# A seven-slot ring shared by raw weights and low parts, and feed-forward loops written out, in a hybrid diffusion trunk

## Chip, cores and metric

One core of one Trainium2 chip. The metric is the device time of one execution in microseconds (us); the kernel before has a median of 1847.39 us over three runs (1846.86 to 1849.39).

## What is computed

Two post-norm layers over 512 tokens (256 latent, 256 context; in the last sub-layers only the 256 latent ones), model width 1024, all in float32. Each layer is a half-step SwiGLU feed-forward, a token mixer, and another half-step SwiGLU; every sub-layer has its own shift, scale and gate, which come out of one long matrix-vector product with `ada_w`. Cut to what matters here:

```python
def ffn_sublayer(z, mm, slot, w1, w2, g, b):
    y = MACARON_WEIGHT * swiglu(mod_input(z, mm, slot), w1, w2)   # silu(h @ w1a) * (h @ w1b) @ w2
    return gated_post_norm(z, y, mm, slot, g, b)                  # layer_norm(alpha z + gate y)

for i in range(DEPTH):                                            # DEPTH = 2, FFN_HIDDEN = 2816
    m  = (silu(c)     @ ada_w[i] + ada_b[i])                      # 9 x 1024 modulation values
    mc = (silu(c_ctx) @ ada_w[i] + ada_b[i])
    h, hc = ffn_sublayer(h, m, 0, ...), ffn_sublayer(hc, mc, 0, ...)
    y, yc = even_mixer(...) if i % 2 == 0 else odd_mixer(...)     # Hyena + GLA; grouped attention
    h, hc = gated_post_norm(h, y, ...), gated_post_norm(hc, yc, ...)
    h = ffn_sublayer(h, m, 2, ...)                                # hc too while a later layer needs it
```

## The kernel before

**Products in three parts.** Features lie on the partitions, tokens on the free axis. Every float32 product is made of three matmuls in the type fp32r (`split_product`, L1415 to L1419): high part of the weight by high part of the input, low part of the weight by high part of the input, high part of the weight by low part of the input.

**Units.** The weights are cut into 357 units, numbered n = 0 to 356 in the order in which TensorE uses them. A unit has up to 1024 columns of 128 partitions (512 KB). Four engines pass a unit on: SyncE loads it (`load_unit`, L447, into `raw[:, n % 4]`); ScalarE casts it to its high part (`split_hi`, L583, into `w_hi[:, n % 4]`); VectorE subtracts (`split_lo`, L859, into `w_lo[:, n % 4]`); TensorE uses it (24 matmuls for a unit of w1) and counts `w_used` up. The load of unit n waits until the low part of unit n-4 is made, the cast of unit n until TensorE is through with unit n-4.

**A feed-forward.** There are four, `ffn(0)` to `ffn(3)`, each in two halves. A half has 11 steps, a step being two units of w1 (gate and up) that yield one chunk of the hidden layer, and then 8 outputs of two units of w2 each. In step j ScalarE takes Silu of the first bank (L646) and casts the hidden chunk (L650); VectorE multiplies the second bank into it (`tmp_b`, L1037, which counts `hraw_ready` up) and subtracts for its low part (L1040). Between these each of them splits the units n0+2j+4 and n0+2j+5, where n0 is the first unit of the half. The results of w1 go round four PSUM banks: TensorE begins unit n0+4 when `hraw_ready` says that the banks of units n0 and n0+1 were read. In the first half of a feed-forward the first four units are worked side by side (`first_four`, L1488), because the input arrives chunk by chunk from the layer norm; all four end within the last 24 matmuls. In the second half they are worked one after the other.

**Loops.** Steps 2 to 7 of a half are a hardware loop of three turns of two steps on SyncE, ScalarE and VectorE, and units 4 to 19 one of four turns of four units on TensorE.

**The ada work.** The modulation of the next sub-layers is made by VectorE beside the feed-forwards: in five of the eight halves (both of `ffn(0)` and `ffn(1)`, the first of `ffn(2)`) 16 pieces of `ada_w` (768 KB each) are loaded by SyncE into two buffers and multiplied into `acc` (`add_ada`, L871 to L885), two instructions for a piece, one in the half of `ffn(2)`. The first piece of a half also waits until GpSimd has set `acc` to zero (L536). Steps 0 to 12 of a half (the last two are outputs of w2) take 1, 1, 1, 2, 1, 2, 1, 2, 1, 1, 1, 1, 1 pieces. In steps 0 and 1 the piece comes at the end of the step:

```python
for j in range(2):
    hidden_step(n0 + 2 * j, m0 + j, j)
    if a:
        add_ada(a, *ADA_FIRST[j], used + j, 16 * (ada_loads(a, 1 - j) + 1))
```

In the later ones the first piece lies between the low part of unit n+4 and `tmp_b` of the step (`between`), a second one at the end.

**Around the feed-forwards.** Six layer norms (`normalise`, `layer_norm`, `apply_ln`) run through VectorE, ScalarE and TensorE in turn; on VectorE up to two low parts of the next units lie between the diagonal of 1/std (L990) and the centring (L1001). At the start SyncE loads the ada rows of slot 0, then the first four units, then x (`hz`, 2 MB).

Of the kernel before, what the change touches and what calls it, by code (L numbers as in the profile page):

```python
# [7 lines left out]
ALU = mybir.AluOpType  # L8
# [7 lines left out]
P = 128  # L16
# [33 lines left out]
RING = 4  # L50
# [40 lines left out]
ADA_FIRST = ((6, 0, 1), (6, 1, 0))  # L91
ADA_BODY = ((0, 1, 1), (0, 0, 0), (3, 0, 0))
ADA_LAST = ((7, 0, 1), (7, 1, 0), (3, 1, 1), (4, 1, 0), (5, 1, 1))
# [8 lines left out]
def ada_loads(a, buf):  # L102

    return 0 if a == 0 else KC // 2 + (9, 7)[buf] * (a - 1)
# [144 lines left out]
def hybrid_trunk(nc, x_t, par_d, w1_d, w2_d, ada_d, ew_d, ev_d, eo_d, ow_d, ov_d, oo_d, gu_d,  # L249
# [4 lines left out]
    with ExitStack() as ctx:  # L254
# [139 lines left out]
        def unit_source(n, i=0):  # L394

            kind, at, cols = plan.units[n]
            if kind == "w1":
                layer, f, j, g = at
                return w1_d[layer, f, j + 2 * i, g]
# [33 lines left out]
        def hidden(t, j, i, nt):  # L433

            if isinstance(i, int):
                return t[:, j, 0:nt]
            return t[:, bass.ds(j + 2 * i, 1), 0:nt].rearrange("p a t -> p (a t)")

# [5 lines left out]
        def _(sp):  # L444
            pos = [0]

            def load_unit(n, i=0):  # L447
                cols = plan.units[n][2]
                if n >= RING:
                    sp.wait_ge(s["lo_ready"], n - RING + 1 + 4 * i)  # L450
                sp.dma_start(raw[:, n % RING, 0:cols], unit_source(n, i)).then_inc(raw_in[n % RING], 16)
# [6 lines left out]
            def load_ada(a, k, half, buf, after, i=0):  # L458

                if a is None:  # L460
                    return
                if after is not None:
                    sp.wait_ge(s["ada_used"], after)
# [16 lines left out]
            load_to(RING)  # L480
            sp.dma_start(hz[:], x_t).then_inc(s["x_in"], 16)
            for fi, (_, _, _, _, adas) in enumerate(FFNS):
                for half in range(2):
                    a = ADA_ORDER.index(adas[half]) if adas[half] else None
                    n0, _ = plan.base[("w1", fi, half)]
                    used = ada_before(a) if a else 0
                    if a:
                        sp.wait_ge(s["ada_turned"], turned_before(a))
                        if a == 1:
                            sp.wait_ge(s["ada_product"], KC)  # L490
                        if a == 3:
                            sp.wait_ge(s["gla_out"], GH)
                    for j in range(2):
                        load_to(n0 + 6 + 2 * j)
                        load_ada(a, *ADA_FIRST[j], None)
                    with sp.Fori(0, 3) as i:
                        for jj in range(2):
                            load_unit(n0 + 8 + 2 * jj, i)
                            load_unit(n0 + 9 + 2 * jj, i)

                            for x in ((0, 1), (2,))[jj]:
                                load_ada(a, *ADA_BODY[x], used + (1, 2, 4)[x] + 3 * i, i)
                    pos[0] = n0 + 20
                    for x, piece in enumerate(ADA_LAST):
                        load_to(n0 + 22 + 2 * max(x - 1, 0))

                        load_ada(a, *piece, used + (9, 11, 12, 13, 14)[x])
                    load_to(n0 + 22 + 2 * KC + 2)
# [62 lines left out]
        def _(act):  # L571
# [67 lines left out]
            def ffn(fi):  # L639
                nt = FFNS[fi][3]  # L640

                def hidden_step(n, m, j, i=0):


                    act.wait_ge(s["w_used"], n + 1 + 4 * i)
                    A.activation(tmp_a[:, m % 2, 0:nt], jbank(j0 + n - n0)[:, 0:nt], ACT.Silu)\  # L646
                        .then_inc(s["silu_ready"], 1)
                    split_hi(n + 4, i)
                    act.wait_ge(s["hraw_ready"], m + 1 + 2 * i)
                    A.copy(hidden(h_hi, j, i, nt), tmp_b[:, m % 2, 0:nt]).then_inc(s["hhi_ready"], 1)  # L650
                    split_hi(n + 5, i)

                for half in range(2):
                    n0, j0 = plan.base[("w1", fi, half)]
                    m0 = (2 * fi + half) * HH
                    split_to(n0 + 4)
                    for j in range(2):
                        hidden_step(n0 + 2 * j, m0 + j, j)
                    with act.Fori(0, 3) as i:
                        for j in (2, 3):  # L660
                            hidden_step(n0 + 2 * j, m0 + j, j, i)
                    for j in range(8, HH):
                        hidden_step(n0 + 2 * j, m0 + j, j)
                    pos[0] = n0 + 26
# [6 lines left out]
            def hyena_filter():  # L671
# [8 lines left out]
                for i in range(4):  # L680
# [4 lines left out]
                    if i == 1:  # L685
                        split_to(RING)
# [162 lines left out]
        def _(dve):  # L849
# [1128 lines left out]
```

## Time and profile before

| | before |
|---|---|
| median of 3 runs | 1847.39 us (1846.86 to 1849.39) |
| profiled execution, first to last instruction (span) | 1844.1 us |
| PE busy | 1753.3 us, 95% of the span |
| DVE busy | 1216.7 us, 66% |
| ACT busy | 644.7 us, 35% |
| DMA | 249.60 MB, 135 GB/s over the span |
| mean granted TensorE clock | 0.968 |

The profiled execution is told by its span alone; the median of the runs is 3.3 us longer, which is what lies around the span. PE is TensorE, DVE VectorE, ACT ScalarE, POOL GpSimd, SP SyncE. A matmul is shown longer than the distance between two starts, since matmuls overlap, so the distance between starts tells more than the busy time does. A clock of 1.00 is 2.4 GHz, 0.50 is 1.2 GHz.

### The profile page before, as it was taken

Reading aid. Unit: us, or ns where it says so; the run is one execution under the profiler, and the core shown is the slowest. Engines: PE = TensorE matmul, PEld = TensorE weight load, DVE = VectorE, ACT = ScalarE, POOL = GpSimd, SP = SyncE. Lnnn points to the kernel's source line nnn. Section 1 sums busy time; section 2 is a strip of 40 time slices with the busy share of each in tenths; the row PEclk is TensorE's granted clock in tenths of the full one; section 3 lists DMA queues with packets and bytes.
Section 4 is the critical chain, followed back from the end, with each engine's and each line's share of the span. In section 5 each row is a group of like instructions: output and inputs, shape, how many; then the busy total and the mean of one; then the engine's idle time right before and its main releaser. Section 6 shows DMA issues by size and latency. Waiting matters only on the chain.

```text
span 1844.1 us, 23284 instructions
## 1 busy us (share of the span) xinstructions
PE 1753.3 (95%) x8904; PEld 1467.1 (80%) x8904; DVE 1216.7 (66%) x1591; ACT 644.7 (35%) x969; POOL 97.4 (5%) x60
## 2 busy tenths in 40 slices
PE   5899999998999899999999998999999989989997
PEld 4588888886778687788888876888888867789996
DVE  8778767877384637787768797655433565675556
ACT  1432223224463113632222226222222362564443
POOL 1100010010000002100100020000000200010001
PEclk9999999998999969999999998999999989989998
DMA  7645444633233003355445523653332322145653
GB/s 252 237 139 216 152 159 161 219 113 107 85 103 114 12 1 97 107 195 190 139 130 215 180 99 114 232 183 109 109 97 69 109 84 72 41 139 169 206 164 93
DMA packets 67735, 249.60 MB, mean 135 GB/s; under 512 B 7668, under 2 KB 8853, under 8 KB 66374
## 3 DMA queue, kind: packets, MB, share of 16 engines
q1 hardware_dynamic: 65832, 245.45, 39.9%
q0 software_dynamic: 448, 1.57, 0.2%
q10 hardware_dynamic: 1374, 1.48, 0.2%
q8 instruction: 52, 0.85, 0.2%
q14 instruction: 29, 0.24, 0.0%
HBM read 247.43 MB, written 1.05 MB: 135 GB/s over the span
## 4 chain that ended last, share of the span: by engine, by line
PE 58%; DVE 4%; ACT 2%; issue 1%; ACTq 0%; DVEq 0%
PE bank L1417 17%; PE bank L1418 17%; PE bank L1419 17%; PE bank L1728 2%; PE bank L1500 1%; PE bank L1478 1%; DVE w_lo L863 1%; PE bank L1820 1%; ACT tmp_b L611 1%; PE bank L1504 1%; ACT hz L620 0%; DVE state L1264 0%; PE bank L1811 0%; DVE mods L923 0%; DVE stat L1354 0%
## 5 line engine op out<-in xcount | busy, mean ns | idle before, releaser
L1417 PE MATMUL bank<-a_hi,w_hi 128*128 128x512 f32 (+1 forms) x1640 | 593.2, 362 | 6.2 <-DVE w_lo L863 1.7
L1418 PE MATMUL bank<-a_hi,w_lo 128*128 128x512 f32 (+1 forms) x1640 | 591.9, 361 | 0.0
L1419 PE MATMUL bank<-a_lo,w_hi 128*128 128x512 f32 (+1 forms) x1640 | 591.8, 361 | 0.0
L863 DVE TENSOR_TENSOR w_lo<-raw,w_hi 128x1024 fp32r<-128x1024 f32 (+2 forms) x357 | 399.3, 1134 | 166.8 <-ACT w_hi L589 162.5
L589 ACT CAST w_hi<-raw 128x1024 fp32r<-128x1024 f32 (+2 forms) x357 | 338.5, 951 | 320.7 <-PE bank L1419 294.7
L1417 PEld LDWEIGHTS bank<-a_hi,w_hi 128*128 128x128 f32 x1640 | 310.5, 189 | 56.3 <-issue 3.2
L1419 PEld LDWEIGHTS bank<-a_lo,w_hi 128*128 128x128 f32 x1640 | 310.3, 189 | 46.8
L1418 PEld LDWEIGHTS bank<-a_hi,w_lo 128*128 128x128 f32 x1640 | 310.4, 189 | 46.6
L883 DVE SCALAR_TENSOR_TENSOR acc<-ada,scol,acc 128x1536 f32<-128x1536 f32 x144 | 257.8, 1827 | 19.7 <-DMA ada<-in_dram 19.5
L1417 PE MATMUL bank<-h_hi,w_hi 128*128 128x512 f32 (+1 forms) x704 | 255.8, 363 | 0.0
L1419 PE MATMUL bank<-h_lo,w_hi 128*128 128x512 f32 (+1 forms) x704 | 255.3, 363 | 0.0
L1418 PE MATMUL bank<-h_hi,w_lo 128*128 128x512 f32 (+1 forms) x704 | 255.2, 363 | 0.0
L650 ACT CAST h_hi<-tmp_b 128x512 f32 (+3 forms) x88 | 49.9, 567 | 392.7 <-DVE tmp_b L1037 392.7
L962 DVE SCALAR_TENSOR_TENSOR hz<-bank,acol,hz 128x256 f32<-128x256 f32 x136 | 60.6, 479 | 147.5 <-PE bank L1419 147.5
L1417 PEld LDWEIGHTS bank<-h_hi,w_hi 128*128 128x128 f32 x704 | 132.9, 189 | 20.8
L1419 PEld LDWEIGHTS bank<-h_lo,w_hi 128*128 128x128 f32 x704 | 132.9, 189 | 20.7
L1418 PEld LDWEIGHTS bank<-h_hi,w_lo 128*128 128x128 f32 x704 | 132.9, 189 | 20.4
L531 POOL TENSOR_TENSOR sum<-sum,sq 128x512 f32<-128x512 f32 (+1 forms) x36 | 58.9, 1637 | 1189.8 <-ACT sq L636 1189.8
L1040 DVE TENSOR_TENSOR h_lo<-tmp_b,h_hi 128x512 f32 (+3 forms) x88 | 55.1, 626 | 67.2 <-ACT h_hi L650 67.2
L646 ACT ACTIVATE tmp_a<-bank 128x512 f32<-128x512 f32 (+1 forms) x88 | 47.7, 542 | 127.5 <-PE bank L1419 127.2
L1037 DVE TENSOR_TENSOR tmp_b<-tmp_a,bank 128x512 f32<-128x512 f32 (+1 forms) x88 | 54.3, 617 | 55.5 <-PE bank L1419 55.4
L1500 PE MATMUL bank<-a_hi,w_hi 128*128 128x512 f32 (+1 forms) x144 | 57.9, 407 | 18.3 <-ACT a_hi L611 18.3
(241 smaller groups left out, 1406.4 us busy)
## 6 DMA issues: line engine op xcount, KB each, us to landing
raw<-in_dram SPq DMA_DIRECT2D x229, 512.0 KB, 4.2
ada<-in_dram SPq DMA_DIRECT2D x80, 768.0 KB, 4.7
raw<-in_dram SPq DMA_DIRECT2D x64, 384.0 KB, 3.1
raw<-in_dram SPq DMA_DIRECT2D x64, 320.0 KB, 3.3
ada<-in_dram SPq DMA_DIRECT2D x8, 1024.0 KB, 7.4
ada<-in_dram SPq DMA_DIRECT2D x8, 512.0 KB, 7.7
hz<-in_dram SPq DMA_DIRECT2D x1, 2048.0 KB, 14.4
window<-in_dram SPq DMA_DIRECT2D x1, 1024.0 KB, 11.2
```

Of the source, the lines that this page charges most:

```text
L531: g.tensor_tensor(sum2[:, 0:nt], sum2[:, 0:nt], sq[:, c % 2, 0:nt], ALU.add).then_inc(s["s2_added"], 1)
L589: A.copy(w_hi[:, n % RING, 0:cols], raw[:, n % RING, 0:cols]).then_inc(s["hi_ready"], 1)
L650: A.copy(hidden(h_hi, j, i, nt), tmp_b[:, m % 2, 0:nt]).then_inc(s["hhi_ready"], 1)
L863: V.tensor_tensor(w_lo[:, n % RING, 0:cols], raw[:, n % RING, 0:cols], w_hi[:, n % RING, 0:cols].bitcast(F32), ALU.subtract).then_inc(s["l ...
L883: ins = V.scalar_tensor_tensor(acc[:, w, cols], ada[:, buf, :], scalar, acc[:, w, cols], ALU.mult, ALU.add)
L962: ins = V.scalar_tensor_tensor(hz[:, c, cols], jbank(j)[:, cols], acol[:, n, w, 2, c:c + 1], hz[:, c, cols], ALU.mult, ALU.add)
L1037: V.tensor_tensor(tmp_b[:, m % 2, 0:nt], tmp_a[:, m % 2, 0:nt], jbank(j0 + n - n0 + 1)[:, 0:nt], ALU.mult).then_inc(s["hraw_ready"], 1)
L1040: V.tensor_tensor(hidden(h_lo, j, i, nt), tmp_b[:, m % 2, 0:nt], hidden(h_hi, j, i, nt).bitcast(F32), ALU.subtract).then_inc(s["h_ready"], 1)
L1417: pe.matmul(dst, w_at(0), x_at(0), start=first, stop=False)
L1418: pe.matmul(dst, w_at(1), x_at(0), start=False, stop=False)
L1419: return pe.matmul(dst, w_at(0), x_at(1), start=False, stop=last)
L1500: pe.matmul(jbank(j0 + u)[:, 0:nts[u]], w_tile(n0 + u, k)(part), tokens(A_IN, k, nts[u])(0), start=(k == part == 0), stop=False)
```

## The change

- `raw` and `w_lo` become one memory of seven slots. Unit n is loaded into slot n mod 7; its low part is written into slot (n-1) mod 7, where the raw weights of unit n-1 were. `w_hi` gets five slots. Together that is the same twelve slots of memory.
- The load of unit n now waits until TensorE is through with unit n-6; the cast of unit n until it is through with unit n-5. Before the start six units are loaded instead of four, ahead of x. VectorE and ScalarE still split four units ahead (`AHEAD`).
- `split_lo` waits for the end of the low part before it (`lo_ready`).
- The hardware loops are gone on all four engines; every step is written out.
- The ada pieces keep their number for each step (`ADA_AT`), but every step places them in one way: the first between the low part of unit n+4 and `tmp_b`, a second at the end of the step. The pieces take turns in the two buffers; SyncE loads piece p when piece p-2 is used, after the unit loads of its step.

```diff
-RING = 4
+RING = 7
+HI_RING = 5
+AHEAD = 4
+ADA_AT = (1, 1, 1, 2, 1, 2, 1, 2, 1, 1, 1, 1, 1)
...
+        RAW = top[0]
         raw = put("raw", [P, RING, UCOL])
-        w_hi = put("w_hi", [P, RING, UCOL], F32R)
-        w_lo = put("w_lo", [P, RING, UCOL], F32R)
+        w_lo = put("w_lo", [P, RING, UCOL], F32R, at=RAW)
+        w_hi = put("w_hi", [P, HI_RING, UCOL], F32R)
...
-            def load_unit(n, i=0):
+            def load_unit(n):
                 cols = plan.units[n][2]
-                if n >= RING:
-                    sp.wait_ge(s["lo_ready"], n - RING + 1 + 4 * i)
+                if n >= RING - 1:
+                    sp.wait_ge(s["w_used"], n - RING + 2)
...
-            load_to(RING)
+            load_to(RING - 1)
             sp.dma_start(hz[:], x_t).then_inc(s["x_in"], 16)
...
+                    for step in range(STEPS):
+                        load_to(n0 + 2 * step + RING - 1)
+                        if a and step == 0:
...
+                            load_ada(a, 0)
+                            load_ada(a, 1)
+                        if a:
+                            for p in range(2, PIECES):
+                                if steps[p - 2] == step - 1:
+                                    load_ada(a, p)
...
-                if n >= RING:
-                    act.wait_ge(s["w_used"], n - RING + 1 + 4 * i)
-                A.copy(w_hi[:, n % RING, 0:cols], raw[:, n % RING, 0:cols]).then_inc(s["hi_ready"], 1)
+                if n >= HI_RING:
+                    act.wait_ge(s["w_used"], n - HI_RING + 1)
+                A.copy(w_hi[:, n % HI_RING, 0:cols], raw[:, n % RING, 0:cols]).then_inc(s["hi_ready"], 1)
...
-            def split_lo(n, i=0):
+            def split_lo(n):
 
                 cols = plan.units[n][2]
-                dve.wait_ge(s["hi_ready"], n + 1 + 4 * i)
-                V.tensor_tensor(w_lo[:, n % RING, 0:cols], raw[:, n % RING, 0:cols],
-                                w_hi[:, n % RING, 0:cols].bitcast(F32), ALU.subtract).then_inc(s["lo_ready"], 1)
+                dve.wait_ge(s["hi_ready"], n + 1)
+                if n >= 1:
+                    dve.wait_ge(s["lo_ready"], n)
+                V.tensor_tensor(w_lo[:, (n - 1) % RING, 0:cols], raw[:, n % RING, 0:cols],
+                                w_hi[:, n % HI_RING, 0:cols].bitcast(F32), ALU.subtract).then_inc(s["lo_ready"], 1)
...
-                def hidden_step(n, m, j, i=0, between=None):
-
-
-                    split_lo(n + 4, i)
-                    if between:
-                        between()
-                    dve.wait_ge(s["silu_ready"], m + 1 + 2 * i)
-                    dve.wait_ge(s["w_used"], n + 2 + 4 * i)
+                def hidden_step(n, m, j, pieces):
+
+                    split_lo(n + AHEAD)
+                    for p in pieces[:1]:
+                        add_ada(a, p)
+                    dve.wait_ge(s["silu_ready"], m + 1)
+                    dve.wait_ge(s["w_used"], n + 2)
                     V.tensor_tensor(tmp_b[:, m % 2, 0:nt], tmp_a[:, m % 2, 0:nt], jbank(j0 + n - n0 + 1)[:, 0:nt],
                                     ALU.mult).then_inc(s["hraw_ready"], 1)
...
+                    split_lo(n + AHEAD + 1)
+                    for p in pieces[1:]:
+                        add_ada(a, p)
...
-                    for j in range(2):
-                        hidden_step(n0 + 2 * j, m0 + j, j)
-                        if a:
-                            add_ada(a, *ADA_FIRST[j], used + j, 16 * (ada_loads(a, 1 - j) + 1))
-                    with dve.Fori(0, 3) as i:
-                        for j in (2, 3):
-                            hidden_step(n0 + 2 * j, m0 + j, j, i, (lambda: body_piece(j - 2, i)) if a else None)
-                        if a:
-                            body_piece(2, i)
+                    for j in range(HH):
+                        hidden_step(n0 + 2 * j, m0 + j, j, pieces(j))
...
-                return lambda part: (w_hi, w_lo)[part][:, n % RING, k * width:(k + 1) * width]
+                return lambda part: (w_hi[:, n % HI_RING], w_lo[:, (n - 1) % RING])[part][:, k * width:(k + 1) * width]
...
-                    with pe.Fori(0, 4) as i:
-                        for u in range(4, 8):
-                            if u % 2 == 0:
-                                pe.wait_ge(s["hraw_ready"], m0 + u // 2 - 1 + 2 * i)
-                            project(n0 + u, j0 + u, nt, i)
-                    for u in (20, 21):
+                    for u in range(4, 2 * HH):
                         bank_read(pe, j0 + u)
                         project(n0 + u, j0 + u, nt)
```

## Rows read from the trace of the kernel before

**Rows 1.** Windows inside feed-forwards: width, busy of PE, PEld, DVE, ACT, POOL; clock, DMA.

```profile
251.00:432.00 181.00, 181.00 (x813) 149.38 (x811) 136.50 (x139) 50.80 (x66) 11.31 (x6) 1.00 0.48 166
...
1648.00:1827.00 179.00, 178.63 (x1488) 178.64 (x1489) 104.78 (x137) 80.39 (x121) 6.89 (x6) 1.00 0.56 171
```

**Rows 2.** What PE waited for: us in total, times, longest.

```profile
PE bank L1728 <- DVE state L1264: 2.7, 1, 2.7
...
PE bank L1417 <- DVE w_lo L863: 1.7, 3, 0.7
```

**Rows 3.** Timeline of PE across a loop turn in ffn(0): start, us, instruction.

```profile
123.16 0.39 PE L1419 MATMUL bank<-a_lo,w_hi 128*128 128x512 f32 x1
...
123.38 0.39 PE L1417 MATMUL bank<-a_hi,w_hi 128*128 128x512 f32 x1
```

**Rows 4.** Timeline, ffn(0), first half, step 0 on DVE; unit n0+4 on PE.

```profile
100.52 0.68 DVE L1037 TENSOR_TENSOR tmp_b<-tmp_a,bank 128x512 f32<-128x512 f32 x1
...
101.62 0.39 PE L1417 MATMUL bank<-a_hi,w_hi 128*128 128x512 f32 x1
```

**Rows 5.** Timeline, ffn(0): the first ada piece, at the end of step 0.

```profile
103.99 3.54 DVE L883 SCALAR_TENSOR_TENSOR acc<-ada,scol,acc 128x1536 f32<-128x1536 f32 x2
```

**Rows 6.** Timeline, ffn(1), first half, step 0; unit n0+4 on PE.

```profile
758.10 5.24 POOL L536 MEMSET acc<- 128x6144 f32 x1 [31.48 <-DVE a_lo L1013]
...
762.18 0.68 DVE L1037 TENSOR_TENSOR tmp_b<-tmp_a,bank 128x512 f32<-128x512 f32 x1
...
763.35 0.39 PE L1417 MATMUL bank<-a_hi,w_hi 128*128 128x512 f32 x1
```

**Rows 7.** Timeline, ffn(2), first half, step 0, unit n0+4 and the ada piece.

```profile
1141.37 0.68 DVE L1037 TENSOR_TENSOR tmp_b<-tmp_a,bank 128x512 f32<-128x512 f32 x1
...
1142.54 0.39 PE L1417 MATMUL bank<-a_hi,w_hi 128*128 128x512 f32 x1
...
1144.84 1.81 DVE L883 SCALAR_TENSOR_TENSOR acc<-ada,scol,acc 128x1536 f32<-128x1536 f32 x1
```

**Rows 8.** Timeline, ffn(0), second half, step 0 on DVE.

```profile
271.10 0.69 DVE L1037 TENSOR_TENSOR tmp_b<-tmp_a,bank 128x512 f32<-128x512 f32 x1 [2.72 <-PE bank L1419]
```

**Rows 9.** Timeline, ffn(3), step 0 and unit n0+4 on PE.

```profile
1647.82 0.41 DVE L1037 TENSOR_TENSOR tmp_b<-tmp_a,bank 128x256 f32<-128x256 f32 x1
...
1648.37 0.38 PE L1417 MATMUL bank<-a_hi,w_hi 128*128 128x256 f32 x1 [1.54 <-DVE tmp_b L1037]
```

**Rows 10.** Windows, columns as in Rows 1, at waits and falls of the clock.

```profile
600.12:603.53 3.41, 1.76 (x4) 0.87 (x5) 0.91 (x1) 1.59 (x4) 0.00 (x0) 1.00 0.41 118
...
654.73:661.00 6.27, 5.77 (x35) 5.80 (x36) 0.36 (x2) 0.00 (x0) 0.00 (x0) 0.50 0.00 0
...
740.06:743.48 3.42, 3.42 (x9) 2.67 (x9) 2.33 (x4) 3.35 (x7) 0.00 (x0) 0.50 0.44 176
```

**Rows 11.** Chain of waits: eight matmuls at the lower clock and at the full one.

```profile
739.86 3.58 PE bank L1500 x8
...
747.19 1.81 PE bank L1500 x8
```

**Rows 12.** Timeline of DVE: L907 waits for L906; two low parts don't wait for each other.

```profile
61.89 2.31 DVE L906 STREAM_TRANSPOSE ada<-acc 128x2048 f32<-128x2048 f32 x1 [0.29 <-PE bank L1460]
64.23 2.29 DVE L907 TENSOR_REDUCE turned<-ada 128x64 f32<-128x2048 f32 x1
...
447.89 2.36 DVE L863 TENSOR_TENSOR w_lo<-raw,w_hi 128x1024 fp32r<-128x1024 f32 x2
```

**Rows 13.** The page, part 6: DMA issues, KB, us to landing.

```profile
raw<-in_dram SPq DMA_DIRECT2D x229, 512.0 KB, 4.2
...
hz<-in_dram SPq DMA_DIRECT2D x1, 2048.0 KB, 14.4
```

**Rows 14.** Timeline of the start: issue of x on SP, first use of x on ACT.

```profile
53.72 0.46 SPq L481 DMA_DIRECT2D hz<-in_dram  x1
...
76.92 1.09 ACT L611 ACTIVATE a_hi<-hz,acol 128x256 fp32r<-128x256 f32 x2 [3.25 <-DVE acol L931]
```

More of the change, by code:

```diff
@@ L86, with ada_steps @@
 SUB_OF_FFN = (0, 2, 3, 5)
-ADA_FIRST = ((6, 0, 1), (6, 1, 0))
-ADA_BODY = ((0, 1, 1), (0, 0, 0), (3, 0, 0))
-ADA_LAST = ((7, 0, 1), (7, 1, 0), (3, 1, 1), (4, 1, 0), (5, 1, 1))
+STEPS = HH + 2
+ADA_AT = (1, 1, 1, 2, 1, 2, 1, 2, 1, 1, 1, 1, 1)
+def ada_steps():
+    return [step for step, n in enumerate(ADA_AT) for _ in range(n)]
 ADA0_COLS = 2 * D
@@ L102, in ada_loads @@
 def ada_loads(a, buf):
-    return 0 if a == 0 else KC // 2 + (9, 7)[buf] * (a - 1)
+    return 0 if a == 0 else KC // 2 + PIECES // 2 * (a - 1)
 def turned_before(a):
@@ L398, in unit_source @@
                 layer, f, j, g = at
-                return w1_d[layer, f, j + 2 * i, g]
+                return w1_d[layer, f, j, g]
             if kind == "w2":
@@ L431, in first_unit @@
             return plan.base[(name, 0)][0]
[L433 to L437, printed above, removed]
         block = ctx.enter_context(nc.Block())
@@ L456, in load_to, with load_ada @@
                     pos[0] += 1
[L458 to L463, printed above, removed]
+            def load_ada(a, p):
+                if p >= 2:
+                    sp.wait_ge(s["ada_used"], ada_before(a) + p - 1)
                 layer, slot = ADA_ORDER[a]
-                sp.dma_start(ada[:, buf, :], ada_d[layer, slot, k + i][:, half * ADA_PIECE:(half + 1) * ADA_PIECE])\
-                    .then_inc(ada_in[buf], 16)
+                k, half = divmod(p, 2)
+                sp.dma_start(ada[:, half, :], ada_d[layer, slot, k][:, half * ADA_PIECE:(half + 1) * ADA_PIECE])\
+                    .then_inc(ada_in[half], 16)
             for t, d in ((feats, feats_d), (fw1, fw1_d), (fw2, fw2_d)):
@@ L485, in _ @@
                     n0, _ = plan.base[("w1", fi, half)]
-                    used = ada_before(a) if a else 0
-                    if a:
[L488 to L492, printed above, removed]
-                    for j in range(2):
[L494 to L508, printed above, removed]
+                    steps = ada_steps()
+                    for step in range(STEPS):
+                        load_to(n0 + 2 * step + RING - 1)
+                        if a and step == 0:
+                            sp.wait_ge(s["ada_turned"], turned_before(a))
+                            if a == 1:
+                                sp.wait_ge(s["ada_product"], KC)
+                            if a == 3:
+                                sp.wait_ge(s["gla_out"], GH)
+                            load_ada(a, 0)
[4 more added lines that the diff above has]
+                                    load_ada(a, p)
+                    load_to(n0 + 2 * HH + 2 * KC)
                 if fi == 0 or fi == 2:
@@ L1075, in ffn @@
                         sum_z(SUB_OF_FFN[fi], oc, j1 + oc, half)
-                        if a and oc < 2:
-                            last_piece(3 + oc)
+                        for p in pieces(HH + oc):
+                            add_ada(a, p)
                         if a and 2 <= oc <= 5:
@@ L1427, in _, with unit_split, project @@
             A_IN, H_IN = (a_hi, a_lo), (h_hi, h_lo)
-            def unit_split(n, i=0):
-                pe.wait_ge(s["lo_ready"], n + 1 + 4 * i)
-            def project(n, j, nt, i=0, order=None, each=None):
-                unit_split(n, i)
-                order = order or range(KC)
-                for at, k in enumerate(order):
-                    if each:
-                        each(at, k)
-                    ins = split_product(jbank(j)[:, 0:nt], w_tile(n, k), tokens(A_IN, k, nt), at == 0, at == KC - 1)
+            def unit_split(n):
+                pe.wait_ge(s["lo_ready"], n + 1)
+            def project(n, j, nt):
+                unit_split(n)
+                for k in range(KC):
+                    ins = split_product(jbank(j)[:, 0:nt], w_tile(n, k), tokens(A_IN, k, nt), k == 0, k == KC - 1)
                 ins.then_inc(s["w_used"], 1)
```

77 lines of the change are left out of this document (30 added, 47 removed).

## Prediction

> **What bounds the kernel now.** I began with the windows inside the feed-forwards, since 304 of the 357 units are used there. TensorE is busy for 181.00 of 181.00 us while both VectorE and ScalarE have room, and even with 256 tokens it is busy for 178.63 of 179.00 [rows 1]. Busy time overstates matmuls, so the distance between starts has to be looked at too: eight matmuls of 512 columns take 1.81 us, 0.226 each [rows 11], and the 1488 of 256 columns in the last feed-forward fill 178.63 us at 0.120 each [rows 1]. The reader is to see that TensorE sets the pace there with nothing between its matmuls. The list of waits then says what a better supply of weights could give back: TensorE waited for a low part three times, 1.7 us in all [rows 2]. That is 0.1% of the time. Whatever the ring and the written-out loops improve, they can't return more than that and what a loop turn costs. The question is therefore what the new order can take.
>
> **Loops written out.** Across a turn of TensorE's loop the start distance is 123.38 - 123.16 = 0.22 us [rows 3], the distance inside. There are 4 turns in each of 8 halves; I take 0 for them, with 32 x 0.01 = 0.3 us as the bound of a gain. Turns on VectorE, ScalarE and SyncE lie beside a TensorE that is never short of work, so they are worth 0 as well; that cover is the full matmul queue of [rows 1].
>
> **The ring.** A load was free to start when unit n-4 was split, which happens four units ahead of TensorE; now it starts when TensorE is through with unit n-6. The cast of unit n comes, by its place in ScalarE's order, when TensorE is through with unit n-4. Two units lie between. In w1 with 512 tokens that is 2 x 24 x 0.226 = 10.8 us, in w1 of `ffn(3)` 2 x 24 x 0.12 = 5.8 us, against 4.2 us of landing and 0.5 of issue [rows 13, 14]. In w2 of `ffn(3)` it is (18 + 15) x 0.12 = 4.0 us, so a cast may come 0.7 us late there. The cast and the low part need some 2.3 us, and TensorE wants the unit three units later, at least (15 + 18 + 15) x 0.12 = 5.8 us; 3.5 us of cover are left, less 0.7. Cost 0. The bound above is the 0.7 us once at the entry of each w2 half of `ffn(3)`, 1.4 us, if that cover is gone.
>
> **The start.** Two more units go ahead of x. x was issued at 53.72 and took 14.4 us [rows 13, 14]. Even at x's own pace of 2048 KB in 14.4 us, 1024 KB more would take 7.2 us, and with two more issues at 0.46 x would land at 53.72 + 14.4 + 7.2 + 0.9 = 76.2 us. ScalarE first uses it at 76.92, having waited 3.25 us for VectorE's coefficients [rows 14]. Cost 0, with little left if the slow bound is true.
>
> **The wait for the low part before.** Two low parts in a row take 2.36 us, so the second starts 1.13 us after the first if each lasts 1.23 [rows 12]. An instruction that waits for its forerunner starts 0.03 us after its end (61.89 + 2.31 to 64.23), one without a wait about 0.1 before it [rows 12]. So each low part directly behind another costs some 0.12 us more. On the path that matters are four in a row at the start (3 such places), pairs in the layer norms after `ffn(0)`, `ffn(1)` and `ffn(2)` (3) and one pair in the attention: 7 x 0.12 = 0.8 us.
>
> **The first ada piece.** This is the step that I expect to decide. In step 0 the piece moves from the end to a place ahead of `tmp_b`, and `tmp_b` frees the bank that unit n0+4 needs. In the first half of a feed-forward TensorE ends units n0 to n0+3 together and wants that bank at once.
> - `ffn(0)`: `tmp_b` started at 100.52, lasted 0.68, and TensorE began unit n0+4 at 101.62 [rows 4]: 0.4 us of slack. The piece takes 3.54 us [rows 5]. From the end of `tmp_b` to the matmul that waited for it I read 1648.37 - 1648.23 = 0.14 us [rows 9]. New start: 100.52 + 3.54 + 0.68 + 0.14 = 104.88, later by 3.2 us (0.1 less if the instructions overlap).
> - `ffn(1)`: here the piece has a wait of its own, GpSimd's zeroing of `acc`, 758.10 + 5.24 = 763.34 [rows 6]. VectorE now stands in that wait with `tmp_b` behind it: 763.34 + 3.54 + 0.68 + 0.14 = 767.70 against 763.35, later by 4.3 us. `tmp_b` used to begin at 762.18.
> - `ffn(2)`: one instruction of 1.81 us; 1141.37 + 1.81 + 0.68 + 0.14 = 1144.00 against 1142.54 [rows 7], later by 1.5 us.
> - `ffn(3)` has no pieces: 0. In the second halves VectorE sat idle for 2.72 us before `tmp_b`, which began at 271.10 [rows 8], and TensorE wants the bank two units (10.9 us) after the one it has just ended: 0.
>
> Sum 9.0 us. What is late next: step 1 has one piece. Two low parts (2.4), `tmp_b` and its low part (1.4), a piece (3.5) and the waits for ScalarE between them make some 8.5 us, and TensorE wants `tmp_b` again after 10.9. VectorE gains 2 us on it and keeps ahead afterwards; a step with two pieces takes some 12 us but stands between steps with one. ScalarE's casts and the low parts for n0+5 and n0+6 come behind `tmp_b` as before, 5.4 and 10.9 us before their use. SyncE now waits for piece p-2 ahead of some unit loads, some 8 us into a step, when the next unit is still more than a unit away from its cast. I take 0 beyond the three waits.
>
> **The clock.** A wait of TensorE for 1.83 us or so left the clock at 1.00 (1.76 us busy in the window at 600.12), while the wait of 2.7 us before L1728 ended in a stretch at 0.50 [rows 2, 10]. Eight matmuls took 3.58 us in a stretch at 0.50 [rows 10, 11] and 1.81 at full clock, so a fall costs 1.8 us. The wait of 1.5 us shouldn't bring one, that of 4.3 probably will, that of 3.2 may: 1.8 to 3.6 us, of which I take 2.7, with 0 and 5.4 as ends.
>
> **Sum.** 9.0 + 0.8 + 2.7 = 12.5 us on the profiled execution's span of 1844.1 us, 1856.6. The median of the runs lies 3.3 us above that span: 1847.4 + 12.5 = 1859.9, put at 1860. Its own range: waits 8.5 to 9.5, low parts 0 to 1, clock 0 to 5.4, others -0.3 to 1.4, together 1855.6 to 1864.7.
>
> **Rivals.**
> - *Written-out loops win (faster).* The Trainium skill, page "Runtime: NRT & Kernel Launch", section "Instruction fetch mechanics", says that a taken branch outside the fetched pages stalls the engine for a fetch, and prefers unrolled code. Without that page: if turns cost TensorE something, there are 32. To end over 0.2% below before, they would have to give back 12.5 + 3.7 = 16.2 us, 0.51 us a turn; then 1843.7 us. The row across a turn shows at most 0.01 [rows 3], and the window of 181 us with its turns has no gap. The trace speaks against it. Chance 0.02.
> - *No change that can be told.* The pieces stay hidden, because TensorE or VectorE is not where the trace puts it by those 0.4 us, or something later takes the shift up. Time 1847.4 + 0.8 = 1848.2. Against it stands that the piece is nine times the slack of [rows 4] and that no wait of the layer norm depends on another engine than those shifted. Chance 0.04.
> - *VectorE falls behind for more than one step.* If a two-piece step needs more than 12 us, the debt reaches the bank wait again: 3 such steps in each of 5 halves, 1 us each, 15 us more, 1875. For it: VectorE has 136.50 of 181 us busy [rows 1], with its work bunched. Against: the one-piece steps give back 2 us each. It decides when a pair of steps takes more than 21.8 us. Chance 0.07.
> - *Loads come late.* The shorter look-ahead meets ada pieces of 768 KB and a burst of four loads after `first_four`. If landings grow from 4.2 to 10 us in `ffn(3)` and the mixers, six to eight entries of about 1 us: 1867. Chance 0.05.
> - The forecast has 0.82.
>
> **How the numbers follow.** About 0.2%, 3.7 us, is what a measurement here can tell from no change. Faster comes from the first rival and some noise, 0.02; the same from the second, 0.04; slower is the rest, 0.94. The range 1855 to 1866 holds the forecast's own range and about a fifth of the last two rivals' chance.
>
> **What would show it.** Right: three waits of `PE <- DVE tmp_b` in front of unit n0+4 of `ffn(0)`, `ffn(1)` and `ffn(2)`, about 3, 4 and 1.3 us, each with an ada instruction of VectorE ending just before `tmp_b`; the windows inside the feed-forwards otherwise full; a stretch of lower clock behind one or both of the longer waits; ScalarE's wait for TensorE at the cast smaller. Wrong: no such waits; waits for `w_lo` of over 2 us in all (the ring); a second series of `tmp_b` waits at steps 3, 5 or 7 (VectorE); a first use of x that waits for the DMA (the start).

## The result and the profile after

The changed kernel has a median of 1863.14 us (1861.3 to 1865.07, 4 runs) against 1847.62 (1846.86 to 1849.39, 4 runs) beside it: ratio 1.0078, 95% interval 1.0061 to 1.0095, so 15.5 us slower (11.3 to 17.6). The profiled execution has a span of 1863.0 us against 1844.1, 18.9 more, at a mean granted clock of 0.960 against 0.968.

The page of the changed kernel, parts 1, 3 and 6. TensorE does the same 8904 matmuls in 7.8 us more of busy time; the loads of `raw` take no longer to land than before, x takes 1.1 us longer from its issue [rows 13]; the written-out program shows in the bytes of the instruction queue (0.85 MB before).

```profile
PE 1761.1 (95%) x8904; PEld 1472.2 (79%) x8904; DVE 1218.9 (65%) x1591; ACT 642.8 (35%) x969; POOL 98.8 (5%) x60
...
q8 instruction: 71, 1.16, 0.3%
...
raw<-in_dram SPq DMA_DIRECT2D x229, 512.0 KB, 3.5
...
hz<-in_dram SPq DMA_DIRECT2D x1, 2048.0 KB, 15.5
```

What TensorE waited for (us in total, times, longest), the row that grew, from 1.5 us once, and the one that the ring was to change:

```profile
PE bank L1392 <- DVE tmp_b L1025: 9.8, 4, 4.3
...
PE bank L1392 <- DVE w_lo L854: 1.4, 3, 0.8
```

One of the four waits for `tmp_b` is the old 1.5 us in `ffn(3)` [rows 9]. The other three stand in front of unit n0+4 of `ffn(0)`, `ffn(1)` and `ffn(2)`. Here is the first, in the timeline of step 0 (start, us, instruction, and in brackets the idle time before it): low part, the piece, `tmp_b`, and only then the matmul.

```profile
100.35 1.23 DVE L854 TENSOR_TENSOR w_lo<-raw,w_hi 128x1024 fp32r<-128x1024 f32 x1 [0.97 <-ACT w_hi L584]
...
101.50 3.54 DVE L872 SCALAR_TENSOR_TENSOR acc<-ada,scol,acc 128x1536 f32<-128x1536 f32 x2
...
104.95 0.68 DVE L1025 TENSOR_TENSOR tmp_b<-tmp_a,bank 128x512 f32<-128x512 f32 x1
...
105.69 0.50 PE L1392 MATMUL bank<-a_hi,w_hi 128*128 128x512 f32 x1 [2.92 <-DVE tmp_b L1025]
```

In `ffn(1)` VectorE itself first waits 1.30 us for GpSimd's zeroing:

```profile
766.48 5.24 POOL L531 MEMSET acc<- 128x6144 f32 x1 [32.53 <-DVE a_lo L1002]
...
771.75 3.55 DVE L872 SCALAR_TENSOR_TENSOR acc<-ada,scol,acc 128x1536 f32<-128x1536 f32 x2 [1.30 <-POOL acc L531]
...
775.22 0.68 DVE L1025 TENSOR_TENSOR tmp_b<-tmp_a,bank 128x512 f32<-128x512 f32 x1
...
775.96 0.80 PE L1392 MATMUL bank<-a_hi,w_hi 128*128 128x512 f32 x1 [4.25 <-DVE tmp_b L1025]
```

And in `ffn(2)`, with the single instruction of a half piece:

```profile
1158.48 1.81 DVE L872 SCALAR_TENSOR_TENSOR acc<-ada,scol,acc 128x1536 f32<-128x1536 f32 x1
...
1160.21 0.68 DVE L1025 TENSOR_TENSOR tmp_b<-tmp_a,bank 128x512 f32<-128x512 f32 x1
...
1160.94 0.50 PE L1392 MATMUL bank<-a_hi,w_hi 128*128 128x512 f32 x1 [1.13 <-DVE tmp_b L1025]
```

The bracket is short of the whole loss, since a matmul is shown longer than its share. The matmuls before these three start at 102.39, 771.32 and 1159.42; the distances of 3.30, 4.64 and 1.52 us less the usual 0.23 are losses of 3.1, 4.4 and 1.3 us, 8.8 together.

The windows (width, busy of PE, PEld, DVE, ACT, POOL, granted clock, DMA) behind the first two waits show the lower clock, for 3.41 and for 6.83 us; the third row is part of the layer norm behind `ffn(1)`. The interiors of the feed-forwards are as full as before [rows 1]:

```profile
106.18:109.59 3.41, 3.41 (x10) 2.63 (x9) 2.81 (x3) 2.48 (x4) 0.00 (x0) 0.50 0.92 328
775.19:782.02 6.83, 6.06 (x14) 4.80 (x15) 5.69 (x7) 2.99 (x4) 0.00 (x0) 0.50 0.77 271
1119.94:1140.42 20.48, 12.72 (x32) 8.45 (x33) 13.73 (x34) 9.95 (x18) 0.00 (x0) 0.50 0.21 86
257.00:437.00 180.00, 180.00 (x809) 148.72 (x809) 136.38 (x139) 49.75 (x66) 11.14 (x6) 1.00 0.50 166
1667.00:1846.00 179.00, 178.77 (x1490) 178.77 (x1490) 105.15 (x137) 80.79 (x121) 7.71 (x6) 1.00 0.57 173
```

Following the same matmul in two traces tells where time went. I do it against before, and against the first experiment below (the changed kernel with the pieces of steps 0 and 1 put last), which turned out to be the better control. Each number is the start in the changed kernel less the start in the other, in us:

| matmul | less before | less the control |
|---|---|---|
| at the end of `first_four` of `ffn(0)` | 1.0 | 0.6 |
| middle of `ffn(0)`, behind wait and low clock | 5.8 | 5.4 |
| mixer, at 470 us | 6.7 | 5.8 |
| end of `first_four` of `ffn(1)` | 8.2 | 4.4 |
| middle of `ffn(1)` | 15.5 | 11.7 |
| before n0+4 of `ffn(2)` | 17.1 | 12.3 |
| behind it | 18.5 | 13.7 |
| last one inside `ffn(3)` | 18.9 | 13.9 |

Against the control 13.5 of the 13.9 us arise at the three places: 4.8, 7.3 and 1.4 us. The start, the layer norms and the mixer move the rest by +0.6 to -1.4 at a time, 0.4 in sum. The other 5.0 us against before lie mostly between the middle of `ffn(0)` and `ffn(2)`, outside the feed-forwards, and belong to the executions, not to the change: the control has them too and yet the same median as before. One sign of them is TensorE's wait for the output of the layer norms (`a_hi`), 18.3 us in before, 20.7 in the changed kernel and 21.5 in the control.

### The profile page after: what moved, and what is told of

It is laid out like the page before. It is cut to its first block, busy times and chain, and to the rows that moved or that the text cites. A ratio compares the mean times of both kernels' runs of the same rounds, so it can differ in the third digit from the quotient of the medians.

```text
span 1863.0 us, 22426 instructions
## 1 busy us (share of the span) xinstructions
PE 1761.1 (95%) x8904; PEld 1472.2 (79%) x8904; DVE 1218.9 (65%) x1591; ACT 642.8 (35%) x969; POOL 98.8 (5%) x60
## 4 chain that ended last, share of the span: by engine, by line
PE 56%; DVE 4%; ACT 3%; issue 1%; POOL 0%; ACTq 0%; DVEq 0%
PE bank L1392 17%; PE bank L1394 17%; PE bank L1393 17%; PE bank L1695 1%; ACT tmp_b L606 1%; PE bank L1450 1%; ACT hz L615 1%; PE bank L1472 1%; PE bank L1787 1%; DVE w_lo L854 1%; DVE state L1239 0%; PE bank L1778 0%; DVE stat L1329 0%; DVE mods L912 0%; PE bank L1476 0%
## 5 line engine op out<-in xcount | busy, mean ns | idle before, releaser
L854 DVE TENSOR_TENSOR w_lo<-raw,w_hi 128x1024 fp32r<-128x1024 f32 (+2 forms) x357 | 403.4, 1130 | 218.7 <-ACT w_hi L584 210.8
L1392 PEld LDWEIGHTS bank<-a_hi,w_hi 128*128 128x128 f32 x1640 | 311.5, 190 | 66.1 <-DVE tmp_b L1025 11.3
L644 ACT CAST h_hi<-tmp_b 128x512 fp32r<-128x512 f32 (+1 forms) x88 | 50.0, 568 | 388.8 <-DVE tmp_b L1025 388.8
L1392 PEld LDWEIGHTS bank<-h_hi,w_hi 128*128 128x128 f32 x704 | 132.9, 189 | 20.7
L1393 PEld LDWEIGHTS bank<-h_hi,w_lo 128*128 128x128 f32 x704 | 132.9, 189 | 20.5
L640 ACT ACTIVATE tmp_a<-bank 128x512 f32<-128x512 f32 (+1 forms) x88 | 47.8, 544 | 180.4 <-PE bank L1394 180.3
L1028 DVE TENSOR_TENSOR h_lo<-tmp_b,h_hi 128x512 fp32r<-128x512 f32 (+1 forms) x88 | 55.1, 626 | 55.8 <-ACT h_hi L644 55.8
L1472 PE MATMUL bank<-a_hi,w_hi 128*128 128x512 f32 (+1 forms) x144 | 57.7, 406 | 20.7 <-ACT a_hi L606 20.7
## 6 DMA issues: line engine op xcount, KB each, us to landing
hz<-in_dram SPq DMA_DIRECT2D x1, 2048.0 KB, 15.5
window<-in_dram SPq DMA_DIRECT2D x1, 1024.0 KB, 12.3
```

What stands on the lines that cost most here:

```text
L644: A.copy(h_hi[:, j, 0:nt], tmp_b[:, m % 2, 0:nt]).then_inc(s["hhi_ready"], 1)
L854: V.tensor_tensor(w_lo[:, (n - 1) % RING, 0:cols], raw[:, n % RING, 0:cols], w_hi[:, n % HI_RING, 0:cols].bitcast(F32), ALU.subtract).then ...
L1028: V.tensor_tensor(h_lo[:, j, 0:nt], tmp_b[:, m % 2, 0:nt], h_hi[:, j, 0:nt].bitcast(F32), ALU.subtract).then_inc(s["h_ready"], 1)
L1392: pe.matmul(dst, w_at(0), x_at(0), start=first, stop=False)
L1393: pe.matmul(dst, w_at(1), x_at(0), start=False, stop=False)
L1472: pe.matmul(jbank(j0 + u)[:, 0:nts[u]], w_tile(n0 + u, k)(part), tokens(A_IN, k, nts[u])(0), start=(k == part == 0), stop=False)
```

## Experiments

Medians and ratios are against runs of the kernel before on the same chip, whose medians were 1847.92 (29 runs, 1844.80 to 1852.93) for experiments 1 to 4, 1847.09 (21 runs) for 5, 7, 8 and the first attempt of 9 and 10, and 1850.07 (21 runs) for 6 and the second attempt. Since the medians of before differ by 3 us from group to group, only ratios can be compared across groups.

**1. The changed kernel, with the pieces of steps 0 and 1 behind `tmp_b`.** Ring, written-out loops and own wait stay.

```diff
 split_lo(n + AHEAD)
-for p in pieces[:1]:
+early = 0 if j < 2 else 1
+for p in pieces[:early]:
     add_ada(a, p)
...
-for p in pieces[1:]:
+for p in pieces[early:]:
     add_ada(a, p)
```

> The changed kernel with one thing put back: in steps 0 and 1 of a half the ada piece comes at the end of the step again, behind tmp_b. Ring, written-out loops and the wait for the low part before stay. Theory A (the first piece holds the bank of unit n0+4 back, 8.8 us of waits in the trace after, and the falls of the clock behind them): 1847.6 + 0.8 for the low parts = 1848.4 us, between 1847 and 1850, no wait for tmp_b in ffn(0), ffn(1) and ffn(2). Theory B (the shorter look-ahead of the loads or the wait between low parts costs the rest): 1852 to 1863, and the three waits gone all the same.

Measured: 1847.62 us, ratio 0.9998 (0.9987 to 1.0008), span 1849.1. Of the waits for `tmp_b` only that of `ffn(3)` is left. The whole loss is gone, and the ring, the own wait and the loops together are worth nothing that can be measured: the interval leaves room for -2.4 to +1.5 us.

```profile
PE bank L1393 <- DVE tmp_b L1026: 1.5, 1, 1.5
PE bank L1393 <- DVE w_lo L854: 1.4, 3, 0.7
```

**2. The kernel before, with only the piece of step 0 moved ahead of `tmp_b`.**

```diff
-hidden_step(n0 + 2 * j, m0 + j, j)
-if a:
-    add_ada(a, *ADA_FIRST[j], used + j, 16 * (ada_loads(a, 1 - j) + 1))
+def first(j=j):
+    add_ada(a, *ADA_FIRST[j], used + j, 16 * (ada_loads(a, 1 - j) + 1))
+hidden_step(n0 + 2 * j, m0 + j, j, 0, first if a and j == 0 else None)
+if a and j == 1:
+    first()
```

> The kernel before with one thing of the change: the ada piece of step 0 stands ahead of tmp_b; ring of four, loops as they were. Theory A: waits of 3.1, 4.4 and 1.3 us before unit n0+4 of the first halves, 8.8 us, and 2 to 7 us for falls of the clock: 1858 to 1863 us. Theory B: the waits appear but the time is at most 1856, because the rest of the 15.5 us comes from ring and loops.

Measured: 1862.88 us, ratio 1.0082 (1.0065 to 1.0099), span 1858.6. By the medians this one move makes a loss as large as that of the whole change (1.0078). Its trace places only part of it: the three waits and the lower clock behind them make 9.6 of the 14.5 us between the spans, and 4.7 of the rest arise between the middle of `ffn(0)` and the end of `first_four` in `ffn(1)`, where the control has 3.5 more than before as well. So this trace alone doesn't show that the medians' whole 15 us come from the three places; the comparison with the control does. Its list of waits has the row that grew:

```profile
PE bank L1419 <- DVE tmp_b L1037: 8.7, 4, 3.0
```

Its `ffn(1)` differs from the changed kernel's, though. The timeline:

```profile
765.97 5.24 POOL L536 MEMSET acc<- 128x6144 f32 x1 [32.68 <-DVE a_lo L1013]
...
771.30 3.54 DVE L883 SCALAR_TENSOR_TENSOR acc<-ada,scol,acc 128x1536 f32<-128x1536 f32 x2
...
772.25 0.39 PE L1421 MATMUL bank<-a_lo,w_hi 128*128 128x512 f32 x1
774.76 0.68 DVE L1037 TENSOR_TENSOR tmp_b<-tmp_a,bank 128x512 f32<-128x512 f32 x1
...
775.57 0.49 PE L1419 MATMUL bank<-a_hi,w_hi 128*128 128x512 f32 x1 [2.94 <-DVE tmp_b L1037]
```

TensorE came out of the layer norm with more left to do: its last matmul of `first_four` starts 6.3 us after the zeroing does, against 4.8 in the changed kernel (766.48 to 771.32). The layer norm before it had 17.1 us at the lower clock, in the changed kernel 13.7. The zeroing was over in time, and the wait cost 3.32 - 0.23 = 3.1 us instead of 4.4. Ten of the twelve traces have 4.7 to 5.0 us between the two points; only this one and experiment 1, which also has 17.1 us at the lower clock there, have 6.3. The clock behind it stayed at the full level:

```profile
775.00:782.00 7.00, 6.43 (x28) 5.35 (x29) 4.90 (x7) 4.63 (x7) 0.00 (x0) 1.00 0.31 94
```

**3. The kernel before, with only the loops written out.**

```diff
-with pe.Fori(0, 4) as i:
+for i in range(4):
...
-with dve.Fori(0, 3) as i:      # and the same on ACT and SP
+for i in range(3):
```

> The kernel before with only the hardware loops written out on all four engines. Theory A: no change, 1847.6 us within 1.5 (a turn of TensorE's loop costs at most 0.01 us). The rival that turns cost something: faster by 32 turns x its price, 1840 to 1845. The rival that written-out code costs fetches: slower, 1850 or more.

Measured: 1848.95 us, ratio 1.0002 (0.9991 to 1.0013), span 1843.7. The shift against before stays between -0.3 and -0.6 us from the first feed-forward to the end, so that none of the 32 turns of TensorE's loop gives back anything that the trace can show.

**4. The kernel before, with each low part waiting for the one before it** (outside the loops).

```diff
 dve.wait_ge(s["hi_ready"], n + 1 + 4 * i)
+if isinstance(i, int) and n >= 1:
+    dve.wait_ge(s["lo_ready"], n)
```

> The kernel before with only the wait of each low part for the one before it added (outside the hardware loops, where TensorE never runs short). Theory A: 7 places of 0.12 us on the path, 0.8 us, 1848.4 us. Rival: more than 3 us, if the waits fall on the path more often than at seven places or turn a window of the clock.

Measured: 1848.6 us, ratio 1.0003 (0.9994 to 1.0011). The price is seen in a pair of low parts, 2.36 us before [rows 12]:

```profile
448.63 2.55 DVE L865 TENSOR_TENSOR w_lo<-raw,w_hi 128x1024 fp32r<-128x1024 f32 x2
```

That is 0.19 us for a wait. The changed kernel's pair takes 2.55 too. Inside the loops the wait wasn't added.

**5. and 6. The loss divided.** One kernel leaves the piece ahead in `ffn(0)` and `ffn(2)` and puts it last in `ffn(1)`, the other the reverse.

```diff
+early = 0 if j == 0 and a == 3 else 1          # put last in ffn(1) alone
+early = 0 if j == 0 and a in (1, 5) else 1     # put last in ffn(0) and ffn(2)
```

> The changed kernel with the first ada piece at the end of step 0 in ffn(1) alone; ffn(0) and ffn(2) keep it ahead of tmp_b. Theory A: 4.4 us of wait and the fall of the clock behind it (3 us in the trace after) are gone: 1863.1 - 7.4 = 1855.7 us, between 1854 and 1859. If the zeroing of acc is not part of the wait, the gain is as in ffn(0), 3.1 us of wait and up to 1.8 of clock: 1858 to 1860.

> The changed kernel with the first ada piece at the end of step 0 in ffn(0) and ffn(2), ahead of tmp_b in ffn(1) alone: the complement of the run with ffn(1) alone put back. If the three waits add up, what this run is above before and what its complement is above before (9.6 us) make the 15.5 us of the change: 1847.1 + 5.9 = 1853 us; 4.4 us of wait and 0 to 3 us at the lower clock, so 1851.5 to 1855. If they don't add up (a later place takes part of a shift up), it is 1856 or more.

Measured: with `ffn(0)` and `ffn(2)` ahead 1856.74 us, ratio 1.0051 (1.0031 to 1.007); with `ffn(1)` alone ahead 1855.8, ratio 1.0036 (1.0023 to 1.005). 0.51 + 0.36 = 0.87%, within the interval of the whole (0.61 to 0.95%), so the places add up. The second lies 5.7 us above before, as expected, though its time is above the range given, since before was slower in its group. Both kernels also show a longer wait for a low part in the mixer, near 538 us: 2.0 us against 0.4 in experiment 1 and in the changed kernel, and 0.7 in before. The 3.41 us at the lower clock that the others have near 510 us stand behind it. Together that is worth 1.6 us of shift against experiment 1, in both, and is not explained. Their waits for `tmp_b`, in this order:

```profile
PE bank L1393 <- DVE tmp_b L1026: 5.5, 3, 2.9
```

```profile
PE bank L1393 <- DVE tmp_b L1026: 5.6, 2, 4.1
```

**7. The changed kernel, with two pieces ahead in step 0.**

```diff
-ADA_AT = (1, 1, 1, 2, 1, 2, 1, 2, 1, 1, 1, 1, 1)
+ADA_AT = (2, 1, 1, 1, 1, 2, 1, 2, 1, 1, 1, 1, 1)
...
-for p in pieces[:1]:
+early = 2 if j == 0 else 1
+for p in pieces[:early]:
```

> The changed kernel with the suspected cost doubled: two ada pieces ahead of tmp_b in step 0 (step 3 has one instead of two, so the number is the same). Theory A: 3.5, 3.5 and 1.8 us more wait in ffn(0), ffn(1) and ffn(2), 8.8 us, and up to 4 us more at the lower clock: 1872 to 1877 us, waits of about 6.6, 7.9 and 3.1 us. If the piece is not what TensorE waits for, the time stays near 1863.

Measured: 1875.76 us, ratio 1.0149 (1.0128 to 1.017), span 1874.9. VectorE now holds two pieces in front of `tmp_b`, here in `ffn(1)`:

```profile
775.27 7.13 DVE L872 SCALAR_TENSOR_TENSOR acc<-ada,scol,acc 128x1536 f32<-128x1536 f32 x4 [1.30 <-POOL acc L531]
782.32 0.68 DVE L1026 TENSOR_TENSOR tmp_b<-tmp_a,bank 128x512 f32<-128x512 f32 x1
```

```profile
PE bank L1393 <- DVE tmp_b L1026: 18.4, 4, 7.8
```

By the starts the three losses are 6.7, 8.0 and 3.1 us, 17.8 against 8.8: each piece that is added goes one for one onto TensorE (3.6, 3.6 and 1.8 us). The lower clock behind them takes 1.6 us more than in the changed kernel. That accounts for 10.6 of the 11.9 us between the spans.

**8. Experiment 1 with a ring of six slots.** A load then waits for unit n-5, one unit later.

```diff
-RING = 7
+RING = 6
```

> As the run with the piece at the end of steps 0 and 1, but a ring of six slots instead of seven: each load starts when TensorE is through with unit n-5, one unit later. If seven slots leave the cover that was worked out (3.5 us less 0.7 in w2 of ffn(3), where a unit lasts 1.8 to 2.2 us), six still leave about 1 us there: 1848 to 1851 us. If the cover is thinner than worked out, TensorE waits for low parts in ffn(3): 32 units of w2 at up to 1 us each, 1855 or more.

Measured: 1852.55 us, ratio 1.0026 (1.0015 to 1.0036), above the 1848 to 1851 that were expected.

```profile
PE bank L1393 <- DVE tmp_b L1026: 2.3, 3, 1.1
...
PE bank L1393 <- DVE w_lo L854: 1.0, 2, 0.7
```

Against experiment 1 the two new waits cost 0.8 us each, in `ffn(0)` and in `ffn(1)`. They stand in front of unit n0+8, not of n0+4, and nothing is lost inside w2 of `ffn(3)`, where the prediction had its thin place. The timeline of `ffn(0)` shows how a late load comes out as a wait for `tmp_b`. SyncE issues the load at 109.70, behind that of an ada piece, which has to wait until VectorE has used the first piece (105.76 + 3.54 = 109.30). The cast waits 3.26 us for these weights, for which it didn't wait in experiment 1. The low part and the piece of step 1 are late by as much, the low part and the piece of step 2 follow directly, and only then comes `tmp_b` of step 2:

```profile
109.33 0.33 SPq L467 DMA_DIRECT2D ada<-in_dram  x1
...
109.70 0.90 SPq L454 DMA_DIRECT2D raw<-in_dram  x2
...
114.95 1.05 ACT L584 CAST w_hi<-raw 128x1024 fp32r<-128x1024 f32 x1 [3.26 <-DMA raw<-in_dram]
...
121.77 3.54 DVE L872 SCALAR_TENSOR_TENSOR acc<-ada,scol,acc 128x1536 f32<-128x1536 f32 x2
...
125.23 0.68 DVE L1026 TENSOR_TENSOR tmp_b<-tmp_a,bank 128x512 f32<-128x512 f32 x1
...
125.97 0.50 PE L1393 MATMUL bank<-a_hi,w_hi 128*128 128x512 f32 x1 [0.63 <-DVE tmp_b L1026]
```

In experiment 1 this `tmp_b` came 2.5 us before TensorE needed it. Seven slots are enough, and the first to run short are the units behind `first_four`. The rest of the excess has no place in the traces: the ratios differ by 0.28%, the two spans by 0.3 us, but the profiled execution was 1.3 us below its kernel's median here and 3.3 above it in experiment 1.

**9. and 10. Two attempts at a faster kernel**, both from experiment 1. The first makes the low parts of the two next units before each layer norm instead of inside it. The second does that only behind `ffn(2)`, and has ScalarE do a Silu of one column after the last spreading of the mean, so that the change of function comes there and not in front of the first Silu of `ffn(3)`.

```diff
+if half == 1 and oc == KC - 1:
+    split_to(n0 + 22 + 2 * oc + 5)
...
+A.activation(att_stat[:, 2, 0:1], par[:, 0:1], ACT.Silu)     # in the second, behind spread_mean(4)
```

> As the run with the piece at the end of steps 0 and 1, and further: with five high slots the casts and low parts of the third and fourth unit of the next stage are made during the last output of a feed-forward or mixer, not inside the layer norm (2.3 us on VectorE between the diagonal and the centring after feed-forwards, 1.1 us after mixers). Expected: 3 x 2.3 + 2 x 1.1 = 9 us less than that run, 1839 to 1843 us. Rival: the low parts wait for their casts until the last unit is done and push the last sum instead, so that the gain is under 3 us, 1845 to 1849.

> As the run with the piece at the end of steps 0 and 1, and two things more. Casts and low parts of the third and fourth unit are made before the layer norm only behind ffn(2), where no modulation work is in VectorE's way (that layer norm became 1.3 us shorter in the run that did it everywhere). And one Silu of a single column stands in ScalarE's idle time before the last feed-forward, so that the table load of 1.28 us comes there and not in front of tmp_b of step 0 of ffn(3), where TensorE waits 1.5 us. Expected 1.3 + 1.2 = 2.5 us under before: 1844 to 1846 us, just at what can be told. If the table has to be loaded again behind the functions of the layer norm, only 1.3 us.

Measured: 1849.25 us, ratio 1.0009 (0.9998 to 1.0019), and 1847.93, ratio 0.9997 (0.9985 to 1.0009). Neither beats the kernel before. The first missed its expectation, and came out near its rival, low parts that push the last sum. The timeline, of the layer norm behind `ffn(0)`, shows how the gain is lost: four low parts now hold up the last sum in front of the statistics, and where two of them used to cover the broadcast of the statistics, VectorE stands idle for it. In the list of waits TensorE's for the layer norms' output fell from 21.5 us in experiment 1 to 15.3, while that for the last sum rose from 2.7 to 6.0, with its longest, 5.5, behind `ffn(1)`:

```profile
PE bank L1455 <- DVE hz L955: 6.0, 2, 5.5
```

```profile
436.08 5.21 DVE L858 TENSOR_TENSOR w_lo<-raw,w_hi 128x1024 fp32r<-128x1024 f32 x4
441.21 0.87 DVE L955 SCALAR_TENSOR_TENSOR hz<-bank,acol,hz 128x256 f32<-128x256 f32 x2
...
450.58 1.28 DVE L1012 TENSOR_TENSOR tmp_a<-tmp_a,bank 128x512 f32<-128x512 f32 x2 [0.90 <-PE bank L1462]
```

In the second the change of function (1.28 us) did move, and the old wait in `ffn(3)` fell from 1.5 to 0.8 us, too little to be measured. The gain of 2.5 us that was expected of this kernel is not excluded by its interval (0.9985 is 2.8 us). The row of the old wait:

```profile
PE bank L1398 <- DVE tmp_b L1031: 0.8, 1, 0.8
```

## Why the prediction was right, step by step

**The first ada piece: right.** 3.2, 4.3 and 1.5 us were worked out and 3.1, 4.4 and 1.3 measured, 9.0 against 8.8. That it is the cause is shown from both sides: taken back it removes the loss (experiment 1), done alone it makes one as large (2), doubled it doubles the waits (7), and divided it divides (5, 6). GpSimd's zeroing was rightly in the sum for `ffn(1)`, but it is not a fixed term: it counts only if `first_four` ends soon enough after the zeroing begins. 4.8 us in the changed kernel exposed 1.3 us of it, 6.3 in experiment 2 nothing. The prediction took it as certain from one trace; that it came out so in the profiled execution was likely, but partly luck. VectorE had no later debt: no further waits for `tmp_b` at steps 3, 5 or 7.

**The ring: right.** TensorE's waits for low parts are 1.4 us, 1.7 before [rows 2]. The cast now waits much less for TensorE, from these rows of the list of waits of the kernel before and of the changed one:

```profile
ACT w_hi L589 <- PE bank L1419: 294.7, 126, 4.7
```

```profile
ACT w_hi L584 <- PE bank L1394: 156.9, 65, 3.6
...
ACT w_hi L584 <- DMA raw<-in_dram: 34.4, 28, 4.0
```

That sign came true, but the 138 us were not saved: ScalarE's busy time is the same and the span longer, so the waiting stands elsewhere, for example in front of Silu, where the wait for TensorE grew from 127.2 to 180.3 us. It bought nothing either, as TensorE was never short.

**The start: right.** x landed at 55.65 + 15.5 = 71.2 us, with 76.2 as the slow bound. Its first use did not wait for it but for VectorE's coefficients (start us, us, instruction):

```profile
55.65 0.44 SPq L483 DMA_DIRECT2D hz<-in_dram  x1
...
77.92 1.09 ACT L606 ACTIVATE a_hi<-hz,acol 128x256 fp32r<-128x256 f32 x2 [5.22 <-DVE acol L920]
```

That is 1.0 us later than in before [rows 14]. Four low parts in a row stand ahead of it on VectorE; they make 0.6 us of it, as the rows of before and of the changed kernel show:

```profile
70.98 4.62 DVE L863 TENSOR_TENSOR w_lo<-raw,w_hi 128x1024 fp32r<-128x1024 f32 x4
```

```profile
71.44 5.21 DVE L854 TENSOR_TENSOR w_lo<-raw,w_hi 128x1024 fp32r<-128x1024 f32 x4
```

The rest was there when they began (71.44 against 70.98). In experiment 1, with the same start, they began at 69.68, so that part belongs to the execution.

**Loops: right.** 0 was taken, and 1.0002 (0.9991 to 1.0013) measured. By the Trainium skill ("Runtime: NRT & Kernel Launch", "Instruction fetch mechanics") a taken branch to code outside the fetched pages stalls its engine. No stall was seen at these bodies of 96 matmuls, and 1.0002 speaks against one here; whether the branch left the fetched pages no run shows, so the rule itself wasn't tested.

**The own wait: right in kind, 0.12 us each should have been 0.19.** Seven such places would make 1.3 us instead of 0.8, of which only the 0.6 at the start was read on the path, and alone the wait can't be measured (1.0003, or 0.6 us).

**The clock: the term that was mis-sized.** 2.7 us were taken for falls behind the waits, with 5.4 as the upper end. In the profiled execution they cost 1.8 us in `ffn(0)`, 2.9 in `ffn(1)` and 0.1 in `ffn(2)`, 4.8 together. The step that failed is the one that priced every fall at 1.8 us from one row of eight matmuls, and in effect gave the wait of 3.2 us only an even chance of one: both longer waits had one, and behind that of 4.4 us the lower clock lasted 6.83 us, where the row's stretch had 3.42. With the measured sizes, and 1.3 as estimated above, the sum is 8.8 + 1.3 + 4.8 = 14.9 us, and the medians differ by 15.5. The forecast of 1860 was 3.1 us low: the clock gave 2.1 of them and the low parts, if they cost what was estimated, 0.5, while the waits took 0.2 back. It lay inside its range of 1855 to 1866.

**The profiled span.** The prediction took the median to lie 3.3 us above the span, and the kernel's description put all of it down to what lies around the span. That is wrong: in every run on record an execution's time is 1.8 to 1.9 us above its own span. The profiled execution of before therefore took some 1845.9 us, 1.7 below the median, and that of the changed kernel 1864.77, 1.6 above; 15.5 + 1.7 + 1.6 give the 18.9 us between the two spans to 0.1 us. For four kernels whose medians are within some 1.5 us of each other (before, experiments 1, 3 and 4) the spans are 1844.1, 1849.1, 1843.7 and 1846.7, so a median less one span says little below 5 us. The forecast wasn't hurt, since it added the same 3.3 us that it had read from before.

## What to carry to other kernels

On an in-order engine, work without a deadline belongs behind the instruction that gives back a buffer, and where it stands matters only at the step in which the consumer has just used up its whole lead: here at 3 steps of the 55 with a piece in this place. Price such a move by the slack of that instruction (0.3 us here, the 0.4 less the 0.14 from its end to the matmul) and by every wait that the moved work brings with it. Before a ring is made deeper, read how long the consumer waited for what it holds: 1.7 us was all there was to win.

## What the runs showed of the chip

- **The same kind of wait ends in different clocks.** Loss of a wait of TensorE in front of unit n0+4, and what the matmuls of the next 13 us lost beyond 0.227 us each: 3.1 us of wait lost 1.8, 1.8 and 1.7 us in `ffn(0)` (the changed kernel, experiments 2 and 5), 1.7 in `ffn(2)` (experiment 7) and 0.1 in `ffn(1)` (experiment 2). 4.3 us lost 1.6 (experiment 6), 4.4 lost 2.9 (the changed kernel), 6.7 lost 1.8 and 8.0 lost 2.9 (both experiment 7). 1.3 to 1.4 us never lost more than 0.2. So a wait of 3 us or more costs 1.6 to 2.9 us on top, once nothing, and its length alone doesn't say which. What decides wasn't settled.
- **The layer norms move by microseconds between executions.** The layer norm behind `ffn(1)` ran at the lower clock for 10.2 + 3.4 us in before, 20.5 in the changed kernel, and 17.1 in experiments 1 and 2. Before and experiment 1 have the same median and spans 5.0 us apart; 3.5 of these arise between the middle of `ffn(0)` and the end of `first_four` in `ffn(1)`, 0.9 in this layer norm. With one trace for each kernel, what belongs to the kernel can't be told here from what belongs to the execution.
- **An instruction that waits for its forerunner on VectorE loses about 0.19 us** of overlap in a 1.2 us low part (pairs of 2.55 against 2.36 us, four in a row 5.21 against 4.62). It couldn't be measured in the time, as such rows of low parts are few on the path.
